# Hybrid diffusion layer on eight cores: the gated rows are scaled by one GpSimd product, early transfers and all instruction orders are written anew

## The chip, the cores and the metric

The kernel runs on all eight cores of one Trainium2 chip. Each core works alone on one element of the batch; no data goes between cores. The metric is the device time in microseconds (us) of the slowest core, as the median of several runs. TensorE, VectorE, ScalarE, GpSimd and SyncE are called PE, DVE, ACT, POOL and SP in the profile. Each has one program that it runs in order.

## The reference, cut to what matters

```python
# per batch element: x (2048, 1024), ctx (256, 1024), one layer, all f32 in and out
ada = silu(c) @ w_ada + b_ada            # six vectors of 1024: shift, scale, gate, twice
h   = rmsnorm(x) * (1 + scale) + shift   # the same for ctx, with c_ctx
u   = h @ w_in                           # columns: q, k, v, o, gates (mLSTM), q, k, v (attention)
q_m, k_m = silu(conv3(q, k))             # 4 heads of 128
hid = mlstm_forward(...) + mlstm_backward(...)          # states start from ctx
y_m = hid * rsqrt(mean(hid * hid) + EPS) * gain * sigmoid(o)   # per head: "gated rows"
y_a = window_attention(rope(q), rope(k), v, context keys, sink)
x   = x + gate_a * (concat(y_m, y_a) @ w_out)
x   = x + gate_f * (gelu(conv3(a)) * val) @ w_down      # a, val = rmsnorm'(x) @ w_up, D_FF = 2816
out = rmsnorm(x)
```

## The kernel before, in words

Tokens are worked on in tiles of 128: 16 latent tiles and 2 context tiles. Weights come from HBM as f32 and are cast to bf16 by the transfers that POOL issues; x, the rotary table and small tables stay f32 and are issued by SP, as are all transposing transfers.

**Orders.** The work of each engine is a string with one letter per step (`PE_PLAN`, `ACT_PLAN`, `DVE_PLAN`, `POOL_PLAN`, `SP_PLAN`; in PE's each letter is followed by the PSUM bank). `taken` walks the string, and each letter takes the next item of its stage from the lists in `NO`. The strings fix only the order; semaphores fix the times. `PT_PLAN` names the buffer of each attention block.

**First stage (0 to some 140 us).** POOL issues the two f32 blocks of `w_ada` for scale and shift (`wada`, eight transfers), `wkvg`, `wq4`, `wq5`, `wqa`, `wq6`, `wq7`, and then, as the plan's first letter `A`, the first block `adst` of the rest of `w_ada`; `C` issues `wq0` to `wq3` once both products with `wada` are done. SP loads x tiles into three buffers `xbuf` (L1458): the first waits for the first half of `wada` (`d_ada1`), the others for the normalised tile three earlier. ACT squares a tile with a sum (`sq`, L778), POOL makes the reciprocal root (`pow`, L1292 and L1295), ACT scales it (`xn`, L783), PE transposes it (`tr`, L571), ACT and DVE apply scale and shift out of PSUM (`mod`, L796 and L1029) into `hxT`. Then PE multiplies with `wkvg` (`kvg`), `wqa` (`qa`) and `wq` (`conv`); all products with K = 1024 are in the helper `mm8` (L538). Rotation on DVE (`kr`, `qr`, L1513 and L1515) needs the table `ropet`, loaded in four parts between the x tiles, then POOL adds, then SP issues a transposing transfer.

**Middle (140 to 330 us).** Convolutions, v and o projections, attention, and the forward chain of states go side by side.

**Gated rows (337 to 460 us).** Tiles run from 15 down to 0. For each, PE makes scores (`S`), the forward and backward products (`hf`, `hb`) and the next backward state (`bkt`, `bst`); POOL weights v (`vwb`, `vwf`, L1392 and L1399) and decays the state (`bdec`, L1402). ACT scales the forward product into `hsum` (L897), DVE adds the backward one (L1185). Then ACT squares `hsum` into `hsq` (`hq`, L911); POOL multiplies `hsum` by the gated gain `og` in place (L1409); DVE sums `hsq` per head (`red`, L1198); POOL adds EPS (L1414) and takes the power -0.5 (L1417, `hp`); ACT multiplies each head of `hsum` by its factor into `ytm` (`y`, L919, four instructions); SP issues the transposing transfer to `ymT` (L1496); PE multiplies with `wout` (`out`), DVE adds to x (L1204), ACT and POOL normalise (L929, L1422, L1425, L933), PE transposes (`tr2`), and the first three channel blocks of the up projection (`upa`, `upv`, steps u and w) begin. There is one `ytm`, two `hsum` and three `ymT`.

**Channel mixer (460 us to the end).** PE goes through up products (`u`, `w`) and down products (`d`, L735) without a gap; ACT, DVE and POOL work between them, and the last tiles are normalised and stored after the last product.

## Time and profile before

| what | value |
|---|---|
| time, median of 3 runs | 933.09 us (931.23 to 933.82) |
| the profiled execution's own time | 938.34 us |
| its span on the slowest core (core 4) | 936.7 us |
| spans of the eight cores | 921.4 to 936.7 us |
| PE busy | 828.5 us (88%) |
| DVE, ACT, POOL busy | 595.8, 470.4, 366.4 us |
| transfers | 74.22 MB in 67849 packets |

A busy share says little where stages differ: the idle time of PE must be read stage by stage, with what ended it. The views give times from the start of the span; a number behind L is the line in the kernel.

### The profile page before, as it was taken

The numbers are of one execution on the slowest core, as the hardware profiler recorded it, in microseconds if no ns is written. First come the engines' busy times: TensorE is split into PE (matmuls) and PEld (weight loads), VectorE is DVE, ScalarE is ACT, GpSimd is POOL, SyncE is SP. The second block draws the span as 40 slices with busy tenths as digits, with TensorE's granted clock in tenths as the row PEclk, the third lists the DMA queues.
The fourth block names the chain that finished last, engine by engine and source line by source line (L and its number), as shares of the span: only waits on it lengthen the run. The fifth ranks groups of instructions, "written<-read, shape, count | busy, mean of one in ns | idle before, by whom it ended". The sixth has DMA issues, their size and how long they took to land.

```text
span 936.7 us, 17644 instructions; the slowest of 8 cores (921.4 to 936.7 us)
## 1 busy us (share of the span) xinstructions
PE 828.5 (88%) x5658; PEld 450.7 (48%) x5658; DVE 595.8 (64%) x1180; ACT 470.4 (50%) x826; POOL 366.4 (39%) x450
## 2 busy tenths in 40 slices
PE   0267998999999748789999999999999999999996
PEld 0135564545554435455555544555445554555442
DVE  0035686878758598779766555556656556666667
ACT  0457747676866747898783411233213331224553
POOL 4224575677335659787330430061000240001334
PEclk9987998999999969999999999999999999999998
DMA  9998657198760563323574211152101611000223
GB/s 139 210 211 172 152 74 114 22 116 100 84 59 7 79 127 89 87 63 108 115 123 85 45 23 24 23 91 45 23 0 24 110 25 23 1 1 12 90 113 157
DMA packets 67849, 74.22 MB, mean 79 GB/s; under 512 B 32176, under 2 KB 51632, under 8 KB 67760
## 3 DMA queue, kind: packets, MB, share of 16 engines
q0 software_dynamic: 29696, 37.79, 27.6%
q1 hardware_dynamic: 38064, 35.32, 14.9%
q8 instruction: 47, 0.77, 0.3%
q14 instruction: 42, 0.34, 0.1%
HBM read 95.60 MB, written 8.39 MB: 111 GB/s over the span
## 4 chain that ended last, share of the span: by engine, by line
PE 77%; DMA 9%; DVE 5%; issue 4%; ACT 3%; POOL 2%; SPq 1%; POOLq 0%; DVEq 0%; ACTq 0%
PE pp L538 53%; PE pp L735 16%; PE pp L616 2%; PE pp L629 2%; DMA wada<-w_ada 2%; DMA ropet<-rope 2%; DMA xbuf<-ctx 1%; DMA adst<-w_ada 1%; DMA xbuf<-x 1%; DMA x<-x 1%; DMA ymT<-ytm 1%; PE pp L571 1%; DVE sTm L1165 1%; ACT pT L849 1%; ACT xnb L783 1%
## 5 line engine op out<-in xcount | busy, mean ns | idle before, releaser
L538 PE MATMUL pp<-hxT,wub 128*128 128x410 bf16 (+3 forms) x1760 | 327.6, 344 | 1.4 <-ACT ktmb L887 1.0
L538 PEld LDWEIGHTS pp<-hxT,wub 128*128 128x128 bf16 x1760 | 173.4, 99 | 148.5 <-issue 8.6
L962 ACT ACTIVATE fac<-pp,ffcw 128x410 f32<-128x410 f32 (+1 forms) x110 | 75.8, 689 | 166.1 <-PE pp L538 164.7
L1231 DVE SCALAR_TENSOR_TENSOR fac<-pp,ffcw,fac 128x410 f32<-128x410 f32 (+2 forms) x110 | 70.7, 643 | 111.2 <-ACT fac L962 111.0
L969 ACT ACTIVATE fac<-fac 128x410 f32<-128x410 f32 (+1 forms) x110 | 59.5, 543 | 114.1 <-DVE fac L1242 113.9
L1262 DVE TENSOR_TENSOR x<-pp,x 128x512 f32<-128x512 f32 x128 | 87.7, 688 | 38.9 <-PE pp L735 37.7
L735 PE MATMUL pp<-wdb,qT 128*128 128x512 bf16 x384 | 104.8, 382 | 0.0
L1375 POOL DMA_DIRECT2D wub<-w_up x22 | 12.4, 564 | 201.7 <-PE pp L538 196.3
L735 PE MATMUL pp<-wdb,kT 128*128 128x512 bf16 x320 | 90.6, 381 | 0.0
L849 ACT ACTIVATE pT<-pp 128x1024 bf16<-128x1024 f32 x78 | 76.8, 1026 | 13.8 <-PE pp L616 13.1
L1242 DVE SCALAR_TENSOR_TENSOR fac<-pp,ffcw,fac 128x410 f32<-128x410 f32 (+1 forms) x110 | 69.9, 637 | 1.4
L538 PE MATMUL pp<-hxT,wq 128*128 128x414 bf16 (+2 forms) x320 | 62.5, 342 | 0.0
L735 PEld LDWEIGHTS pp<-wdb,qT 128*128 128x128 bf16 x384 | 37.7, 98 | 43.6 <-issue 2.6
L1429 POOL TENSOR_TENSOR wdb<-wdb,gfbc 128x1024 bf16<-128x1024 bf16 x22 | 46.5, 2139 | 19.3 <-ACT gfbc L949 10.1
L1383 POOL DMA_DIRECT2D wdb<-w_down x22 | 11.8, 562 | 95.5 <-PE pp L735 89.5
L735 PEld LDWEIGHTS pp<-wdb,kT 128*128 128x128 bf16 x320 | 31.2, 98 | 35.7 <-issue 3.4
L1255 DVE TENSOR_TENSOR qT<-fac,pp 128x410 bf16<-128x410 f32 (+1 forms) x60 | 34.6, 578 | 11.2 <-PE pp L538 7.2
L538 PEld LDWEIGHTS pp<-hxT,wq 128*128 128x128 bf16 x320 | 29.3, 98 | 25.2 <-issue 4.6
L538 PE MATMUL pp<-wout,ymT 128*128 128x512 bf16 x128 | 33.7, 387 | 8.1 <-ACT ktmb L887 1.9
L814 ACT ACTIVATE acc<-pp,qkcw 128x410 f32<-128x410 f32 (+2 forms) x44 | 29.6, 682 | 20.8 <-PE pp L538 20.1
L1255 DVE TENSOR_TENSOR kT<-fac,pp 128x410 bf16<-128x410 f32 (+1 forms) x50 | 29.0, 579 | 16.5 <-PE pp L538 11.1
L1066 DVE SCALAR_TENSOR_TENSOR acc<-pp,qkcw,acc 128x410 f32<-128x410 f32 (+3 forms) x44 | 27.2, 623 | 17.5 <-ACT acc L814 17.2
(190 smaller groups left out, 1392.0 us busy)
## 6 DMA issues: line engine op xcount, KB each, us to landing
wub<-w_up POOLq DMA_DIRECT2D x22, 512.0 KB, 5.3
adst<-w_ada POOLq DMA_DIRECT2D x16, 512.0 KB, 7.4
xbuf<-x SPq DMA_DIRECT2D x16, 512.0 KB, 8.8
x<-x SPq DMA_DIRECT2D x16, 512.0 KB, 3.8
out<-x SPq DMA_DIRECT2D x16, 512.0 KB, 2.6
wdb<-w_down POOLq DMA_DIRECT2D x22, 256.0 KB, 8.7
wada<-w_ada POOLq DMA_DIRECT2D x8, 512.0 KB, 18.0
wq<-w_qk POOLq DMA_DIRECT2D x8, 256.0 KB, 40.5
```

Of the source, the lines that this page charges most:

```text
L538: ins = e.matmul(ps1(b)[:, c0_:c0_ + n], lhs(k), rhs(k), start=(k == 0), stop=(k == KC - 1))
L735: ins = e.matmul(ps1(b), gT[c % 8][:, q_of(T)], wdb[c % 9][:, half * 512:(half + 1) * 512], start=(c == c0_), stop=(c == c1_ - 1))
L814: e.activation(acc[(n - 1) % 4][:, 0:o1 - o0], ps1(bank_of[("conv", i)])[:, o0 - i0:o1 - i0], AF.Identity, bias=qkcw[:, j, 3:4], scale=qkc ...
L849: e.activation(pT[pb][:].rearrange("p a c -> p (a c)"), ps2(bank_of[("slot", i)]), AF.Exp, scale=0.125).then_inc(a_exp, 1)
L962: e.activation(fac[f][:, 0:o1 - o0], ps1(bank_of[("upa", i)])[:, o0 - i0:o1 - i0], AF.Identity, bias=ffcw[:, c, 3:4], scale=ffcw[:, c, 1:2 ...
L969: e.activation(fac[f][:, 0:o1 - o0], fac[f][:, 0:o1 - o0], AF.Gelu_apprx_tanh).then_inc(a_gelu, 1)
L1066: e.scalar_tensor_tensor(ac[:, s:m], ps1(bank_of[("conv", i)])[:, o0 - i0 - 1 + s:o1 - i0 - 1], qkcw[:, j, 0:1], ac[:, s:m], ALU.mult, ALU ...
L1231: e.scalar_tensor_tensor(ac[:, s:m], ps1(bank_of[("upa", i)])[:, o0 - i0 - 1 + s:o1 - i0 - 1], ffcw[:, c, 0:1], ac[:, s:m], ALU.mult, ALU. ...
L1242: e.scalar_tensor_tensor(ac[:, 0:m], ps1(bank_of[("upa", i)])[:, o0 - i0 + 1:o0 - i0 + 1 + m], ffcw[:, c, 2:3], ac[:, 0:m], ALU.mult, ALU. ...
L1255: e.tensor_tensor(gT[c % 8][:, o0:o1], fac[fac_of(n)][:, 0:m], ps1(bank_of[("upv", i)])[:, 0:m], ALU.mult).then_inc(v_g, 1)
L1262: e.tensor_tensor(xs, ps1(bank_of[("down", i)]), xs, ALU.add).then_inc(v_down, 1)
L1429: e.tensor_tensor(wdb[i % 9][:], wdb[i % 9][:], gfbc[:], ALU.mult).then_inc(g_wdb, 1)
```

## The change

The four ACT instructions of step `y` become one POOL `tensor_tensor` with the factors broadcast along each head. `ytm` gets a second buffer, in the place of `gainh`, so the product waits for the transposing transfer of two tiles earlier instead of one. The addition of EPS leaves `hp`: `hsq` gets a 129th column per head that holds EPS, written once by POOL (step `eps`), and the sum over the row takes it in.

In the first stage x has four buffers (the fourth in the place of `Cst`, whose memset moves behind the last `xn`), and the first x load waits for nothing. The rotary table is stored once per tile row and once for all columns (17 x 64 numbers instead of 16 x 128 per partition) and loaded by one transfer, third in SP's order. `wqa` is laid out in rows of four K blocks and the rest of `w_ada` in contiguous blocks of 256 columns. All five orders are new: in POOL's the first `A` comes behind 53 steps instead of none, and `C` behind 20 instead of 7; in PE's both products with `wada` come first, then the transposes of the first two groups, then a convolution ahead of `kvg`.

```diff
@@ orders
 PE_PLAN = (
-    "a0t0t1a2k0k1t0t1k0k1c2c0q0t0t1t2t3q1q0k3k1k0q3k2t0t1q3q4k5q3q2c0c1c6t7k4t0t7t0c1c7q0q5k4k1s6q3q2s0t4s6t5t0t1s4s6k0q1q3k2"
+    "a0a0t1t0t2t0c2k3k0k1k4c5t6t7t3q3t7q6q7q5q3c2k6k7t1k0c5c3c6t1q7q4k2c1k2t0k7t5t4t0q5q0k3k6q4q2q5s0t7t6t3t4k0k1s6q4q2q5q4k2"
...
 ACT_PLAN = (
-    "xXxXxXtxkXktxxkXkcXxcCXCxxXXtxXxkxXkkXtxkxcXXxctXCcCcxckkxXxXCCkXksstsssCkkckckCkCgcckcgCCsgCsvssccCscCcssCcCsscCcCvsCcc"
+    "xXxxXxXXttxXxxXxcXXckkktCCxxXcXxxxkktkxXXXXcckkcCtCxxXXkxcxCkXXkkstCsCkkskscckcskCckCcgCscCCsvsgCsgcccsCssscCsCvcccCCssc"
...
 DVE_PLAN = (
-    "aatkktkkcCcDCqtttqqkkkqktqqcCctCtktcDqkccCCCqkqkDqOtttqkqmkqqkqckqcCkCkDcccCCgCDpDvmmKKcCcpCcDCcCmDcvCsmcKKcCsCDpcCcCvmm"
+    "aattkkkttctcCCqkDqqckqkqkCtkcqCqtttccCCkkDkkqqcCqtttqqkkqqqkmqkDckCckcDCCccCpDCDcmKvCgmDKcCpccCCmmvcsDccCCscKCCpDcOvCmsK"
...
 POOL_PLAN = (
-    "A11QxxxCxkkxkxkxDxxqxqxkkxqxxqkxkqDxqxqxkqkDqqDkqqkvqqkkqDkqDkoVAV111111111111DDVsDVsDAAsVVsDAVsADsVADAVsDAssVADVADAVsDA"
+    "xxxxxxxQxk1kkxqkxqqDCxxxxkkqqkkDxxqqxxqqkkDqqqkqvqkkDAAqk1kkDoDcqVDVV11sDDsDVA11AssVV1DAsDVVAsA1sDDs1AAVVsDAADsV1AAsV1AA"
...
 SP_PLAN = (
-    "xxxxrxxkxkkxxrkxxxqxxqkkxqxqkkxrxqkkqrlqkqkqqkqqkqqkkqkqpkppppppppppppppp1yy1y1y1y1y11yy11yy1y1y1y11y1yy1FZZZZZZZZZZZZZZ"
+    "xxrxxxxxxkxkxxkxqxxkqqkkxxkkqxxqkqkqlqqkkqqqkqkkkkkpqqqpppppppppppppppy11yyy11y1y1y11yy11yy1y1y11yy1y1FZZZZZZZZZZZZZZZZ"
...
-    ropet = at("ropet", [128, NT, 2, 64], F32, R0)
+    ropet = at("ropet", [128, NT + 1, 64], F32, R0)
...
-    xbuf = [at("xbuf%d" % i, [128, D], F32, R3 + 4096 * i) for i in range(3)]
+    xbuf = [at("xbuf%d" % i, [128, D], F32, R3 + 4096 * i if i < 3 else CST_AT) for i in range(NXB)]
...
-    hsq = at("hsq", [128, 4, 128], F32, R4)
-    ytm = at("ytm", [128, 512], BF16, R4 + 2048)
+    hsq = at("hsq", [128, 4, 129], F32, R4)
+    ytm = [at("ytm%d" % i, [128, 512], BF16, a) for i, a in enumerate((R4 + 2080, GAIN_AT))]
...
@@ scalar
-            elif stage == "y":
-                n = NO["hb"][i]
-                if n > 1:
-                    w.wait_ge(d_ymT[(n - 2) % 3], 16 * ((n - 2) // 3 + 1))
-                w.wait_ge(g_og, n)
-                w.wait_ge(g_hp, n)
-                for h in range(4):
-                    ins = e.activation(ytm[:, h * 128:(h + 1) * 128], hsum[(n - 1) % 2][:, h, :], AF.Copy, scale=fsm[:, (n - 1) % 4, 3, h:h + 1])
-                ins.then_inc(a_y, 1)
@@ gpsimd
-        e.dma_start(out=wqa[:], in_=wqa_d.rearrange("k p n -> p k n")).then_inc(d_wqa, 16)
+        e.dma_start(out=wqa[:].rearrange("p (a k) n -> p a k n", a=2), in_=wqa_d.rearrange("a p k n -> p a k n")).then_inc(d_wqa, 16)
...
-                e.dma_start(out=adst[i % 2][:], in_=wada_d[q][:, :, qu * 256:(qu + 1) * 256]).then_inc(d_adst[i % 2], 16)
+                e.dma_start(out=adst[i % 2][:], in_=wadar_d[q - 2][qu]).then_inc(d_adst[i % 2], 16)
...
+            elif stage == "y":
+                n = NO["hb"][i]
+                if n == 2:
+                    w.wait_ge(v_og, NT)
+                if n > 2:
+                    w.wait_ge(d_ymT[(n - 3) % 3], 16 * ((n - 3) // 3 + 1))
+                w.wait_ge(g_og, n)
+                w.wait_ge(g_hp, n)
+                e.tensor_tensor(ytm[(n - 1) % 2][:].rearrange("p (h d) -> p h d", h=4), hsum[(n - 1) % 2][:],
+                                fsm[:, (n - 1) % 4, 3, :].unsqueeze(2).to_broadcast([128, 4, 128]), ALU.mult).then_inc(g_y, 1)
+            elif stage == "eps":
+                w.wait_ge(v_cout, len(cv_dve))
+                w.wait_ge(g_cout, len(cv_pool))
+                e.memset(hsq[:, :, 128:129], EPS).then_inc(g_eps, 1)
             elif stage == "hp":
...
-                e.tensor_scalar(fsm[:, fi, 3, :], fsm[:, fi, 2, :], EPS, None, ALU.add).then_inc(g_own, 1)
-                own += 1
-                w.wait_ge(g_own, own)
-                e.tensor_tensor(fsm[:, fi, 3, :], fsm[:, fi, 3, :], nhalf[:], ALU.pow).then_inc(g_hp, 1)
+                e.tensor_tensor(fsm[:, fi, 3, :], fsm[:, fi, 2, :], nhalf[:], ALU.pow).then_inc(g_hp, 1)
@@ sync
-                if n == 1:
-                    w.wait_ge(d_ada1, 64)
-                if n > 3:
-                    w.wait_ge(a_xn, n - 3)
-                e.dma_start(out=xbuf[(n - 1) % 3][:], in_=ctx_v[i] if i < NCT else x_v[i - NCT]).then_inc(d_x[(n - 1) % 3], 16)
+                if n > NXB:
+                    w.wait_ge(a_xn, n - NXB)
+                e.dma_start(out=xbuf[(n - 1) % NXB][:], in_=ctx_v[i] if i < NCT else x_v[i - NCT]).then_inc(d_x[(n - 1) % NXB], 16)
             elif stage == "rope":
-                w.wait_ge(a_xn, 3 * i + 1)
-                e.dma_start(out=ropet[:, 4 * i:4 * i + 4, :, :], in_=rope_d[:, 4 * i:4 * i + 4, :, :]).then_inc(d_rope[i], 16)
+                e.dma_start(out=ropet[:], in_=rope_d).then_inc(d_rope, 16)
...
-                e.dma_start_transpose(out=ymT[(n - 1) % 3][:], in_=ytm[:]).then_inc(d_ymT[(n - 1) % 3], 16)
+                e.dma_start_transpose(out=ymT[(n - 1) % 3][:], in_=ytm[(n - 1) % 2][:]).then_inc(d_ymT[(n - 1) % 3], 16)
```

Waits that named `a_y` (L919's semaphore) name `g_y`: the forward product into `hsum` two tiles later, `sf` four tiles later, and the last weight loads. The rotation on DVE reads the table through a strided slice, with as many elements as before.

## Rows read from the trace of the kernel before

**Rows 1.** Busy time per stretch, core 4: length, PE, PEld, DVE, ACT, POOL, clock, DMA share, GB/s.
```profile
0.00:45.60 45.60, 5.39 (x145) 5.32 (x145) 3.20 (x15) 10.57 (x16) 15.21 (x35) 1.00 0.97 174
45.60:80.00 34.40, 20.11 (x108) 12.37 (x109) 11.06 (x34) 20.17 (x34) 9.92 (x19) 0.77 1.12 208
80.00:320.00 240.00, 227.47 (x1986) 124.79 (x1984) 174.65 (x369) 165.07 (x254) 138.74 (x165) 0.97 0.59 81
320.00:346.30 26.30, 12.68 (x197) 9.69 (x198) 21.79 (x41) 14.80 (x25) 14.42 (x15) 0.82 0.80 142
346.30:457.70 111.40, 93.08 (x746) 55.60 (x744) 92.02 (x248) 92.78 (x220) 86.81 (x109) 0.96 0.36 95
457.70:927.40 469.70, 469.70 (x2484) 242.90 (x2482) 288.46 (x474) 165.04 (x279) 98.03 (x106) 0.97 0.24 50
927.40:936.70 9.30, 0.04 (x1) 0.00 (x0) 4.59 (x5) 2.02 (x4) 3.24 (x4) 0.69 0.54 221
```

**Rows 2.** Timeline of PE, 38 to 80 us: start, length, step, idle time before it.
```profile
40.38 1.89 PE L550 MATMUL pp<-sc,wada 128*128 128x2 bf16 x64
45.60 0.61 PE L538 MATMUL pp<-wkvg,hxT 128*128 128x272 bf16 x2 [3.33 <-ACT hxT L796]
57.53 2.95 PE L538 MATMUL pp<-hxT,wq 128*128 128x412 bf16 x16
64.88 3.57 PE L538 MATMUL pp<-wqa,hxT 128*128 128x512 bf16 x8 [4.40 <-DVE acc L1077]
75.30 3.57 PE L571 MATMUL pp<-identb,xnb 128*128 128x128 bf16 x32 [6.85 <-ACT xnb L783]
```

**Rows 3.** Who PE and ACT (20 to 120 us) waited for: total us, times, longest.
```profile
PE pp L571 <- ACT xnb L783: 24.9, 4, 16.4
PE pp L550 <- DMA wada<-w_ada: 20.4, 1, 20.4
ACT xnb L778 <- DMA xbuf<-x: 33.4, 6, 25.6
```

**Rows 4.** Timeline of SP's issues, 20 to 66 us (a length takes in waits between issues).
```profile
20.37 13.97 SPq L1458 DMA_DIRECT2D xbuf<-x  x4
51.91 7.56 SPq L1473 DMA_TRANSPOSE kaT<-krb  x2
```

**Rows 5.** Transfers of `wada` and `wqa`: the issues, and the time from issue to landing under each.
```profile
L1273 POOL DMA_DIRECT2D wada<-w_ada x8: 536/563/774, 1.6 to 5.5; - x8
DMA to landing us min/median/max: 8.7/18.0/31.0
...
L1278 POOL DMA_DIRECT2D wqa<-w_qa x1: 987/987/987, 7.6 to 7.6; - x1
DMA to landing us min/median/max: 54.3/54.3/54.3
```

**Rows 6.** Busy time per early stretch, core 4, columns as in rows 1.
```profile
2.00:20.00 18.00, 0.00 (x0) 0.00 (x0) 1.09 (x5) 1.50 (x2) 9.95 (x21) 1.00 1.00 148
20.00:36.50 16.50, 1.85 (x64) 1.79 (x64) 0.17 (x1) 3.44 (x5) 0.90 (x3) 1.00 1.02 210
62.00:80.00 18.00, 8.28 (x44) 4.92 (x45) 5.78 (x12) 9.92 (x16) 5.96 (x10) 0.56 1.14 217
```

**Rows 7.** Groups by line, 346.3 to 457.7 us (L1324: 120 to 340; L919: 330 to 460).
```profile
L1409 POOL TENSOR_TENSOR hsum<-hsum,og 128x512 f32<-128x512 f32 x16 | 19.5, 1221 | 3.5 <-ACT hsq L911 3.5
L1402 POOL TENSOR_TENSOR Cst<-Cst,gd 128x516 f32<-128x516 f32 x14 | 14.7, 1048 | 6.2 <-DVE Cst L1194 6.2
L1414 POOL TENSOR_SCALAR fsm<-fsm 128x4 f32<-128x4 f32 x14 | 3.2, 232 | 1.2
L1324 POOL TENSOR_TENSOR qrb<-rt,rt 128x512 bf16<-128x512 f32 x8 | 10.0, 1267 | 3.0 <-DMA ya<-qrb 3.0
L919 ACT ACTIVATE ytm<-hsum,fsm 128x128 bf16<-128x128 f32 x60 | 19.2, 396 | 3.9 <-POOL hsum L1409 2.0 <-POOL fsm L1417 1.7
```

**Rows 8.** Timeline of POOL: the first product of a tile's `hsum` with `og`.
```profile
346.27 2.12 POOL L1409 TENSOR_TENSOR hsum<-hsum,og 128x512 f32<-128x512 f32 x1
```

More of the change, by code:

```diff
@@ L782, in scalar @@
                 w.wait_ge(g_pow, n)
[L783 removed]
+                e.activation(xnb[(n - 1) % 8][:], xbuf[(n - 1) % NXB][:], AF.Copy, scale=stat[:, 1, i:i + 1]).then_inc(a_xn, 1)
             elif stage == "mod":
@@ L1281, in gpsimd @@
         e.memset(va1[:, :, :, 64:65], 1.0).then_inc(g_sets, 1)
-        e.memset(Cst[:], 0.0).then_inc(g_sets, 1)
         own = 1
@@ L1295, in gpsimd @@
                 e.tensor_tensor(stat[:, 1, i:i + 1], stat[:, 1, i:i + 1], nhalf[:, 0:1], ALU.pow).then_inc(g_pow, 1)
+            elif stage == "cst":
+                w.wait_ge(a_xn, NTT)
+                e.memset(Cst[:], 0.0).then_inc(g_sets, 1)
             elif stage == "l_wq":
@@ L1562, in _rope_table @@
     inv = 10000.0 ** (-np.arange(16, dtype=np.float64) / 16)
[L1563 to L1569 removed]
+    tab = np.zeros((128, NT + 1, 4, 16), np.float64)
+    for t in range(NT + 1):
+        ang = (row.reshape(NT, 128)[t] if t < NT else col[:128])[:, None] * inv
+        tab[:, t, 0], tab[:, t, 1], tab[:, t, 2], tab[:, t, 3] = np.cos(ang), np.cos(ang), -np.sin(ang), np.sin(ang)
+    return np.ascontiguousarray(tab.reshape(128, NT + 1, 64)).astype(np.float32)
 def _consts():
```

124 lines of the change are left out of this document (60 added, 64 removed).

## The prediction

> **What bounds the kernel now.** I read the span by stages first [rows 1]. From 457.7 to 927.4 us PE is busy for the whole 469.7 us; nothing that DVE, ACT, POOL or a transfer gains there can show, and 9.3 us of final work follow. All that the change can save lies in PE's idle time ahead of 457.7 us. It is 45.6 - 5.4 = 40.2 us before the first projection, 34.4 - 20.1 = 14.3 us up to 80 us, 240 - 227.5 = 12.5 us from 80 to 320, 26.3 - 12.7 = 13.6 us in the passage to the gated rows, and 111.4 - 93.1 = 18.3 us within them. The span is 936.7 us and the profiled execution took 938.3 us, so 1.6 us lie around it; the median of the runs is 933.1 us, 5.2 us less. I make the sum as a difference and take it from both.
>
> The second view is who waited. The largest wait behind the weights is for normalised x tiles: 24.9 us in four waits [rows 3]. PE's timeline places it: the transposes at 75.3 us came 6.85 us late, and the product with `wqa` before them 4.4 us late [rows 2]. ACT in turn waited 33.4 us for x transfers [rows 3]. SP's issues say why: four x loads took from 20.37 to 34.34 us to go out, because the first waited for half of `wada`, and later ones stand behind transposes that took 7.56 us in SP's queue [rows 4]. The transfers are full all this time: a share of 1.00 to 1.14 in the early stretches [rows 6].
>
> **Early part of the change.** Four x tiles and the table now go out in the first microseconds, and four more as buffers come free, so eight tiles (4.2 MB) and 0.56 MB of table are asked for while `wada` loads. Before, the four x loads and a quarter of the table (0.26 MB) went out by 35 us, and about 2 MB of this had moved when the last `wada` landed, at 5.5 + 31.0 = 36.5 us [rows 5]. Some 2.5 to 2.8 MB are new ahead of it. What that costs has two ends. At the pace of the second stretch, 210 GB/s, 2.7 MB take 13 us if they displace `wada` byte for byte. The other end is nothing: the second half of `wada` came in 36.5 - 20.4 = 16.1 us beside x loads, the first in 20.4 - 1.6 = 18.8 us with none [rows 2, 5], and the stretch with both moved 210 GB/s against 148 [rows 6]. I take 6 us, the middle: the second row is the nearer one, but eight tiles are more than it shows.
>
> First 1.9 us for the product of the second half with the vector [rows 2], then DVE's modulation and ACT's scaling follow as before. PE's order now wants a convolution before `kvg`, thus `wq4`, which is queued behind `wkvg`. By the same transfers I estimate its landing before at 47 us (0.8 MB behind 36.5 us, at the pace above with the x share taken off), and so 53 us now. That is 7.4 us after the 45.6 us of the first projection before. But two groups of tiles are transposed by then (32 transposes, 3.57 us at 75.3 us) and both products with `wada` made (2 x 1.89 us) [rows 2]: 7 us of work against 5.4. Idle until then: 53 - 7 = 46 us, 5.8 us more than 40.2.
>
> Behind it, the 14.3 us of waits mostly go. The x tiles five to eight are in their buffers, and ACT needs for each what it needed before, so they are ready while PE works through one convolution, four `kvg` products and another convolution: some 13 us, until about 66 us. `wqa` landed at 7.6 + 54.3 = 61.9 us [rows 5]; 6 us of delay and some gain from its longer rows leave it ahead of PE. What is late next is then ACT, which still has ten tiles to square and scale between its scalings for `hxT`; I leave 2 us of waits. Saved: 14.3 - 2 = 12.3 us. PE's clock is the next term. From 62 to 80 us it was granted 0.56 of full speed in the mean, near its lower level of 1.2 GHz (0.5), in the stretch that holds the long pauses, with 8.3 us busy [rows 6]; without those pauses I take 2.5 us of it back (bounds 0 and 8.3 x 0.44 = 3.7). Sum of the early part: -12.3 - 2.5 + 5.8 = -9 us. Its ends: with 13 us of delay, 7 us worse (-2); with none, 6 us better (-15).
>
> The Trainium skill speaks against this part. "DMA: Bandwidth & Descriptors", section "Queues, rings and completion order", says that each transfer engine takes turns between the queues that have work, packet by packet. Taken strictly, x from SP's queue takes half of the engines from POOL's queue of weights, and that is the end with 13 us; by that rule the early part gives the -2 us. The pace of 148 without and 210 GB/s with x beside it speaks for a cost below that.
>
> Removed with it: an `adst` block of 0.5 MB in the full stretch (the first `A` comes behind 53 steps) and half of the table. I count nothing for them beyond the 6 us; they are part of why I don't take 13. The memset of `Cst` moves behind the last `xn` on POOL, about 1.2 us before any state is there; hidden by the convolutions, 1.2 us if not. The waits for `adst` in the later stretch were single ones; the contiguous layout hides nothing that shows.
>
> **The gated rows.** ACT loses four instructions per tile, 60 of them 19.2 us [rows 7]; it was busy 92.8 of 111.4 us and falls to about 73 [rows 1]. POOL loses the EPS step, 14 x 0.232 = 3.2 us, 3.7 us for 16. It gains 16 products of 128x512, f32 times a broadcast f32, written as bf16. No row shows just this. Below it is `bdec` with a broadcast factor, 1.05 us; above it the rotary sum with the same kinds, 1.27 us, and the `og` product, 1.22 us; the one stretched to 2.12 us is rare [rows 7, 8]. I take 1.2 us, 19.2 us in all (ends 16.8 and 20.3). POOL goes from 86.8 to 86.8 - 3.7 + 19.2 = 102.3 us of 111.4 us: 92%, more than any engine has now. PE and DVE stay at 93 and 92 us. So POOL becomes the engine with the least slack. Its queue now has `y` ahead of the next tile's `vwb`, `bdec` and `og`, and PE's `hb` and `bst` wait for those. The chain of one tile gets shorter: the EPS step (0.23 us) goes, 1.28 us of ACT become 1.2 us, and the second `ytm` takes away the wait for the last transpose. Against each other I take +2 us for the stage. Its ends: -5 us, where ACT was what held the 18.3 us of idle; +15 us, below.
>
> The passage from 320 to 346 us, the stretch from 80 to 320 us, and the tail get new orders with the same instructions. Their idle of 13.6, 12.5 and 9.3 us has no cause that the change names; I count 0, with 3 us either way for the orders. The DVE sum over 516 instead of 512 elements and the one memset for EPS cost nothing: DVE is at 92 of 111 us.
>
> **Sum:** -9 + 2 + 0 = -7 us. Profiled execution 938.3 - 7 = 931.3 us; median 933.1 - 7 = 926 us.
>
> **Rivals.**
> 1. *POOL holds the gated rows up (slower).* POOL had 111.4 - 86.8 = 24.6 us of waits in that stage. If they stay, because each is for a result of another engine in the same loop (6.2 us for DVE's state, 3.5 us for ACT's square [rows 7]), the stage needs 102.3 + 24.6 = 126.9 us: +15.5 us. With -9 early this is +6.5 us, 939.5 us. It decides as soon as more than 9.1 + 9 = 18 us of the waits remain. For it: a queue run in order. Against it: those waits exist because POOL was early, and an engine that falls behind waits less.
> 2. *The weights pay for the early x (same).* 13 us of delay instead of 6: early part -2, gated rows +2, 933 us. For it: the share is 1.00 already [rows 6]. Against: the paces above.
> 3. *The stage gains as well.* ACT at 92.8 us was as full as PE; relieved, with two `ytm`, stage and passage give 7 us in place of taking 2: 933.1 - 9 - 7 = 917 us. For it: ACT had waits of its own for POOL only of 3.9 us and was near full; against it: POOL at 92%.
>
> That the change doesn't do what it says can hardly be: the product, the buffers and the waits are all in the diff.
>
> **How the numbers follow.** Forecast 0.46, rival 1 0.18, rival 2 0.17, rival 3 0.19. Within 0.3% (2.8 us) is what a measurement of this kernel can't tell from no change. The forecast's own range, 921 to 932, lies mostly below 930.3 us; a twentieth falls in between. Faster 0.43 + 0.19 = 0.62; same 0.17 + 0.03 = 0.20; slower 0.18. The range goes from 917 (rival 3) to 937 us, where most of rival 1 is left out. Cases of both signs share the chance, so the own range of the likeliest is the one to hold the reasoning to.
>
> **What would show each step.** In the changed trace: the last `wada` lands at about 42 us (36.5 if x is free, 49 if it displaces byte for byte); the first projection starts at 53 us; PE's idle time after it up to 80 us is 2 to 4 us, and the waits for `xnb` are nearly gone; idle up to 80 us is 48 us instead of 54.5. The new product takes 1.05 to 1.27 us on POOL, POOL is above 90% between the first and last `og` product, and their distance is 111 to 115 us. The down and up products still leave no gap from 460 us on; a gap there would mean that the new orders of the long last stage cost, which I hold for nothing. Wrong would be: a first projection after 58 us, or more than 120 us for the gated rows.

## The result and the profile after

The changed kernel takes **930.0 us** (median of 19 runs, 927.3 us the lowest) against 933.1 us (19 runs) for the kernel before, measured on the same chip. The ratio is 0.9969, with a 95% interval of 0.9957 to 0.9981: faster, by 3.1 us. Forecast was 926.0 us, 7.1 us faster. The sign was right, and less than half of the size came.

The profiled execution took 930.0 us, with a span of 928.5 us on its slowest core, core 3. Spans differ by over 11 us between cores of one execution:

```profile
core 0: 919.9 us, clock 0.971
...
core 3: 928.5 us, clock 0.967
...
core 5: 917.0 us, clock 0.975
```

The time is that of the slowest core, so a single profile says little about a few us. Steadier figures are used below. One is the mean of the eight spans over all compared runs of a kernel: 925.0 us before, 923.9 us after. In some executions two or more cores are granted a clock of 0.94 or less where the others have 0.97, and the time is some 10 us or more longer; the mean spans and the stage times below leave these out, while the recorded ratios of all_old_orders, pool_product_only, x_waits_ada and y_on_act still hold one to three of them each, so for these four the mean span decides. Another figure is PE's idle time per stretch as the mean of the eight cores of the profiled execution (columns: length of the stretch minus PE's busy time, in us). The stretches are fixed in time, so where the changed kernel is ahead they hold later work than before:

```
stretch, us   0-45.6  45.6-80  80-140  140-320  320-346  346-458  458-905
before          40.0     15.1     3.9     11.3     12.7     18.4      0.5
after           39.4      7.6     7.6     13.5     11.9     13.3      2.7
```

Busy time of the changed kernel by stage, core 3, columns as in [rows 1]:

```profile
0.00:45.60 45.60, 5.99 (x150) 5.73 (x151) 2.43 (x14) 11.21 (x16) 11.53 (x28) 1.00 0.98 188
45.60:80.00 34.40, 27.18 (x149) 15.81 (x147) 13.99 (x43) 19.79 (x35) 9.29 (x20) 0.85 0.78 167
80.00:320.00 240.00, 219.56 (x2000) 121.61 (x1997) 175.94 (x368) 167.77 (x259) 141.03 (x174) 0.99 0.53 85
320.00:346.30 26.30, 15.08 (x164) 12.56 (x165) 22.55 (x43) 10.45 (x21) 17.22 (x17) 0.57 0.55 99
346.30:457.70 111.40, 95.90 (x738) 56.43 (x736) 89.42 (x238) 75.87 (x160) 94.71 (x106) 0.93 0.36 93
```

Against [rows 1], the second line has PE busy 27.2 instead of 20.1 us. In the last line ACT fell from 92.8 to 75.9 us and POOL rose from 86.8 to 94.7. The passage, line four, was granted 0.57 of full speed where it had 0.82.

PE's timeline of the changed kernel, 41 to 67 us, answers to [rows 2]:

```profile
41.25 1.85 PE L552 MATMUL pp<-sc,wada 128*128 128x2 bf16 x64 [17.79 <-DMA wada<-w_ada]
...
49.19 2.90 PE L540 MATMUL pp<-hxT,wq 128*128 128x412 bf16 x8 [1.73 <-DVE hxT L1022]
51.89 5.00 PE L540 MATMUL pp<-wkvg,hxT 128*128 128x272 bf16 x32
56.73 1.56 PE L540 MATMUL pp<-hxT,wq 128*128 128x412 bf16 x8
61.95 2.72 PE L573 MATMUL pp<-identb,xnb 128*128 128x128 bf16 x24 [3.67 <-ACT xnb L785]
66.08 3.57 PE L540 MATMUL pp<-wqa,hxT 128*128 128x512 bf16 x8 [1.42 <-DVE hxT L1022]
```

Its waits between 40 and 140 us answer to [rows 3] (the last two rows are the longest of what is left behind the wait for `wada`):

```profile
PE pp L552 <- DMA wada<-w_ada: 17.8, 1, 17.8
PE pp L573 <- ACT xnb L785: 3.9, 2, 3.7
PE pp L573 <- DVE rt L1519: 3.5, 1, 3.5
```

Eight x loads are out by 45.3 us, the first at 3.39 instead of 20.37 us. SP's issues (compare [rows 4]):

```profile
3.39 1.93 SPq L1463 DMA_DIRECT2D xbuf<-x  x2
6.03 39.26 SPq L1463 DMA_DIRECT2D xbuf<-x  x6
```

The issues and landings of `wada` (compare [rows 5]):

```profile
L1267 POOL DMA_DIRECT2D wada<-w_ada x8: 552/578/778, 1.6 to 5.5; - x8
...
DMA to landing us min/median/max: 8.5/20.4/35.6
```

And POOL's groups among the gated rows, 346.3 to 457.7 us (compare [rows 7]; L1414 is the new product):

```profile
L1405 POOL TENSOR_TENSOR hsum<-hsum,og 128x512 f32<-128x512 f32 x15 | 17.4, 1158 | 3.5 <-ACT hsq L913 3.5
L1414 POOL TENSOR_TENSOR ytm<-hsum,fsm 128x512 bf16<-128x512 f32 x15 | 16.6, 1105 | 0.8 <-POOL hsum L1405 0.4
```

The steadiest figure follows one piece of work: where POOL's first product of `hsum` with `og` starts, and how long it takes from there to the end of PE's last matmul. This stage holds nearly all of the gated rows and the whole channel mixer. These are means over the eight cores of each profiled execution (over four for the 571.5 us of before, over six for the 346.0 us of all_old_orders); the kernels are those of the next section:

```
kernel               first og product   from it to PE's last matmul
before                    345.9              571.5
pool_product_only         344.7              576.0
product_two_buffers       345.2              575.6
all_old_orders            346.0              572.1
first_new_orders          338.6              571.6
after                     338.8              572.1
both_cut                  337.4              572.0
y_quarter                 338.4              571.6
one_buffer                334.5              571.5
```

Between single cores the first column differs by some 10 us within a kernel. The last differs by up to 3 us where the later orders are new, and by up to 5 us where they are those of before, so its means are good to about 1 us.

### The profile page after: what moved, and what is told of

Its sections match the earlier page's. It is cut to its first block, busy times and chain, and to the rows that moved or that the text cites. A ratio compares the mean times of both kernels' runs of the same rounds, so it can differ in the third digit from the quotient of the medians.

```text
span 928.5 us, 17508 instructions; the slowest of 8 cores (917.0 to 928.5 us)
## 1 busy us (share of the span) xinstructions
PE 819.9 (88%) x5658; PEld 450.4 (49%) x5658; DVE 593.1 (64%) x1180; ACT 448.4 (48%) x762; POOL 379.6 (41%) x451
## 3 DMA queue, kind: packets, MB, share of 16 engines
q0 software_dynamic: 14592, 37.79, 25.3%
## 4 chain that ended last, share of the span: by engine, by line
PE 67%; DMA 12%; issue 6%; DVE 5%; POOL 5%; ACT 2%; SPq 1%; POOLq 0%; DVEq 0%; ACTq 0%
PE pp L540 45%; PE pp L737 15%; DMA xbuf<-x 5%; DMA ya<-qrb 3%; DMA ymT<-ytm 2%; DMA kaT<-krb 2%; PE pp L631 1%; PE pp L618 1%; POOL qrb L1320 1%; DVE pT L1083 1%; ACT pT L851 1%; POOL vwc L1395 1%; PE pp L560 1%; DVE hxT L1022 0%; DMA x<-x 0%
## 5 line engine op out<-in xcount | busy, mean ns | idle before, releaser
L540 PE MATMUL pp<-hxT,wub 128*128 128x410 bf16 (+3 forms) x1760 | 314.8, 337 | 1.6 <-DVE x L1256 1.4
L540 PEld LDWEIGHTS pp<-hxT,wub 128*128 128x128 bf16 x1760 | 171.0, 98 | 139.9 <-issue 5.5
L1256 DVE TENSOR_TENSOR x<-pp,x 128x512 f32<-128x512 f32 x128 | 85.1, 686 | 45.8 <-PE pp L737 45.4
L1236 DVE SCALAR_TENSOR_TENSOR fac<-pp,ffcw,fac 128x410 f32<-128x410 f32 (+1 forms) x110 | 67.5, 637 | 1.1
L552 PE MATMUL pp<-sc,wada 128*128 128x2 bf16 x128 | 3.7, 165 | 39.4 <-DMA wada<-w_ada 39.4
L780 ACT ACTIVATE xnb<-xbuf 128x1024 bf16<-128x1024 f32 x18 | 19.0, 1055 | 35.2 <-DMA xbuf<-x 34.8
```

The lines of the kernel that those rows point to most:

```text
L540: ins = e.matmul(ps1(b)[:, c0_:c0_ + n], lhs(k), rhs(k), start=(k == 0), stop=(k == KC - 1))
L780: e.activation(xnb[(n - 1) % 8][:], xbuf[(n - 1) % NXB][:], AF.Square, scale=1.0 / 32.0, accum_out=stat[:, 0, i:i + 1]).then_inc(a_sq, 1)
L1236: e.scalar_tensor_tensor(ac[:, 0:m], ps1(bank_of[("upa", i)])[:, o0 - i0 + 1:o0 - i0 + 1 + m], ffcw[:, c, 2:3], ac[:, 0:m], ALU.mult, ALU. ...
L1256: e.tensor_tensor(xs, ps1(bank_of[("down", i)]), xs, ALU.add).then_inc(v_down, 1)
```

## The experiments

Each kernel was timed beside the kernel before. "Mean span" is over the cores and the compared runs. The three without a ratio were run once.

```
kernel               median us  ratio to before, 95%     mean span
before                 933.1                               925.0
after                  930.0    0.9969 (0.9957-0.9981)     923.9
mixer_old_orders       934.6    1.0023 (1.0005-1.0041)     928.1
first_new_orders       930.5    0.9978 (0.9956-0.9999)     922.3
all_old_orders         951.3    1.0108 (1.0037-1.0178)     929.8
pool_product_only      946.5    1.0102 (1.0062-1.0142)     930.1
product_two_buffers    941.0    1.0081 (1.0059-1.0103)     930.4
x_waits_ada            939.0    1.0063 (1.0028-1.0098)     928.9
y_on_act               973.1    1.0440 (1.0391-1.0488)     962.3
ada_cut                931.3    0.9955 (0.9927-0.9984)     922.1
wqa_cut                923.8    one run                    917.5
adar_rows              928.0    one run                    922.3
adar_2kb               928.1    one run                    923.0
both_cut               924.3    0.9922 (0.9905-0.9939)     918.1
kvg_cut                926.8    0.9950 (0.9934-0.9967)     920.0
y_quarter              924.3    0.9900 (0.9879-0.9920)     916.4
one_buffer             923.3    0.9891 (0.9870-0.9913)     916.0
```

### Is the gain given back in the later orders?

**mixer_old_orders**, the changed kernel with the written orders of before in the last stage (up and down products):

```diff
-PE_PLAN, step 431 on: "u5w6u4R2w1w0u2u6u7u3w5u0..."
+PE_PLAN, step 431 on: "w7u2w6u3w6u2w6u3w6u2w6u3..."
...
```

> The changed kernel, with the steps of the channel mixer and of the last normalisation in the order of the kernel before on all five engines; all else as changed. Theory 'given back': the changed kernel is some 8 us ahead when the last product with wout is done (medians of four cores: 472 against 464 us) and loses some 5 us of it behind that, 3 in PE's long stage and 2 to 3 between PE's last product and the end. Then this kernel takes 924 to 926 us, ratio to before 0.990 to 0.993, and its time from the last product to the end falls from about 12.5 to 10 us. Rival 'clock': the 8 us are an accident of the two profiled executions, and the new orders of the mixer cost nothing. Then it takes 930 us, ratio 0.997, like the changed kernel.

**first_new_orders**, with the orders of before from the gated rows on, and the new product right behind its inputs:

```diff
-PE_PLAN, step 288 on: "f2h6f0S2S3B4B6f4h6h0b3b2..."
+PE_PLAN, step 288 on: "h2S7f0B6b0f0B6b2h2f4S0h2..."
...
```

> The changed kernel's code (early transfers, product on POOL, EPS column, two ytm), its orders up to the gated rows, and from there the orders of the kernel before, with the POOL product put right behind the later of its two inputs. Theory 'given back': the first stages alone are worth 6 to 7 us and the old orders behind them lose nothing but what POOL costs in the gated rows (0 to 3 us): 926 to 929 us. Rival 'POOL holds up': the product in an order not made for it costs 5 to 15 us: 932 to 940 us. Rival 'clock': no gain at all, 933 us.

**all_old_orders**, with all of them:

```diff
-PE_PLAN: "a0a0t1t0t2t0c2k3k0k1k4c5..."
+PE_PLAN: "a0a0t0t1a2k0k1t0t1k0k1c2..."
...
```

> The changed kernel's code with all orders of the kernel before (the product on POOL right behind its inputs, one load of the rotary table where the first quarter stood). If the gain of the first stage comes from the early transfers themselves, 927 to 931 us; if it needs the new orders (PE's old order has transposes between the two products with wada, and adst and wq0 to wq3 early in POOL's queue), 932 to 936 us.

With every order of before the new transfers gain nothing ahead of the gated rows: 16.5 us of idle time from 45.6 to 80 us, where before has 15.1, and the first `og` product at 346.0 us against 345.9. (The mean span, 929.8 us, is 4.8 us over before; 2.9 us of this are the end of the program, told below.) With the new orders up to the gated rows the first `og` product comes at 338.6 us, and the mean span is 922.3 us, 7.5 us less. So the early gain needs the new orders of the first stages beside the transfers. Which of them, the convolution ahead of `kvg` in PE's or the later weight loads in POOL's, no run separates. With the new orders of the gated rows and of the last stage as well the mean span is 923.9 us; the two timed ratios, 0.9978 and 0.9969, can't be told apart, and from the first `og` product on the two kernels take 571.6 and 572.1 us. The new later orders thus neither earn nor cost anything that shows. mixer_old_orders says nothing on their worth by itself: it lost 4.2 us of mean span, and on core 3 there is one wait at the place where the two orders were joined that is longer than that.

```profile
PE pp L540 <- DVE fac L1236: 6.3, 1, 6.3
```

The theory that the missing 4 us are given back by the order of the last stage falls.

### The early x loads alone

**x_waits_ada**, the changed kernel with the wait put back that kept the first x load behind the first half of `wada`:

```diff
                 n = NO["x"][i]
+                if n == 1:
+                    w.wait_ge(d_ada1, 64)
                 if n > NXB:
```

> The changed kernel with the one wait put back that kept the first row-tile load behind the first four modulation weight loads; four buffers, one rope load and all orders stay. The step tested is the early part, forecast at 12.3 us less TensorE idle time up to 80 us less 5.8 us of a later start of the weights. If the early rows are the gain: the first square starts near 30 us instead of 21.7, weights land 3 to 5 us earlier, TensorE is idle 50 to 55 us up to 80 us instead of 46.8, and the kernel takes 4 to 8 us longer, 934 to 938 us. Rival (the later start of the weights ate what the rows gained): idle time up to 80 us stays within 1.5 us and the time within 1 us of 930.

The mean span rises by 5.0 us. The mean time of the same executions is 0.33% over before, which makes 0.64% or 5.9 us over after. The first square starts at 29.7 us on cores 1 and 3 instead of 21.7. The last product with `wada` starts at 38.3 instead of 42.8 us (mean of cores 0 to 3), so the early x loads do delay the weights by 4.5 us. PE's idle time up to 80 us is 52.4 us (mean of cores) instead of 47.0. So starting x early is worth 5 to 6 us net of the delay. Forecast for the whole early part was 9 us, but this run keeps its fourth buffer, the single table load and the new orders, so it measures the early start alone.

### The end of the program

The spans end 6.1 us after DVE's last instruction in every kernel with the changed code, whatever its orders, and 3.3 us after it in before and in pool_product_only. The trace's records there: SP's wait for the last output transfer is 0.6 us before the end in before, and 3.4 us before it in after (core 0). What ends in between is POOL's closing record, a DRAIN that starts when its last work is handed over. It lasts 5.82 us in before and 8.67 us in after, alike to 5 ns on all cores, and in both the span ends 0.23 us after it.

**ada_cut**, the changed kernel with the later modulation weights taken from slices of `w_ada` again:

```diff
-                e.dma_start(out=adst[i % 2][:], in_=wadar_d[q - 2][qu])
+                e.dma_start(out=adst[i % 2][:], in_=wada_d[q][:, :, qu * 256:(qu + 1) * 256])
```

> The changed kernel with the sixteen later modulation weight loads (adst) taken out of w_ada again, as slices of 1 KB rows, instead of from the re-cut w_adar. What is looked at is the end of the program. With the changed code, in every order of the work tried, the last GpSimd record (a DRAIN, begun when its last work is handed over) lasts 8.67 us and ends 3.1 us after the last output transfer has been awaited; with the code of before, and with that code plus the one product on GpSimd, it lasts 5.82 us and ends with that wait. Theory A (the length of the DRAIN hangs on the descriptors that GpSimd's transfers have made: 29,696 packets on its queue before, 14,592 after): with the old cut nearly all packets are back, the DRAIN lasts 5.8 us, DVE's end to the span's end is 3.2 instead of 6.1 us, and the kernel is 2.9 us faster than the changed one, about 927 us, ratio to before about 0.994. Theory B (it hangs on GpSimd's instructions: the epsilon column, the moved memset, the strided rope table): it stays at 8.67 us and the time at about 930 us.

The DRAIN is 5.81 us again. The last instruction of DVE on core 0, in the timelines of after and of ada_cut:

```profile
912.50 1.29 DVE L1260 SCALAR_TENSOR_TENSOR x<-x,stat,fnb 128x1024 f32<-128x1024 f32 x1 [0.53 <-POOL stat L1444]
```

```profile
918.81 1.28 DVE L1259 SCALAR_TENSOR_TENSOR x<-x,stat,fnb 128x1024 f32<-128x1024 f32 x1 [0.53 <-POOL stat L1443]
```

Core 0's span is 919.9 us in after (above); in ada_cut, from the view by core:

```profile
core 0: 923.4 us, clock 0.971
```

From DVE's end to the span's end it is 919.9 - 913.8 = 6.1 us in after, and 923.4 - 920.1 = 3.3 us in ada_cut. In the times themselves this is not resolved: the gain on after, 0.0014 in the ratio, is within its interval, and the mean span fell by 1.8 us.

**adar_rows** keeps the new input and cuts it in rows of 1 KB; **adar_2kb** in rows of 2 KB:

```diff
-    wadar_d = inp("w_adar", [4, 4, 128, KC, 256])
+    wadar_d = inp("w_adar", [4, 4, KC // 1, 128, 1, 256])
...
-    wadar_d = inp("w_adar", [4, 4, 128, KC, 256])
+    wadar_d = inp("w_adar", [4, 4, KC // 2, 128, 2, 256])
...
```

> The changed kernel with its separate input w_adar kept, but cut so that adst comes in rows of 1 KB: the packets of before with the tensors of after. Looked at is the closing GpSimd DRAIN alone. If it hangs on the packets: 5.8 us and DVE's end to the span's end 3.2 us. If on the extra input, or on the form of the issue: 8.67 us and 6.1 us.

> As adar_rows, in pieces of 2 KB: 20,736 packets on GpSimd's queue, between the 14,592 of after (DRAIN 8.67 us) and the 28,928 of the old cut (5.81 us). If the length falls with the packets in a straight line it is about 7.4 us; if it knows two lengths only, 5.8 or 8.7 us; if it follows the place of the last packet in a ring, it may be any value.

The DRAIN lasts 5.81 us with rows of 1 KB and 6.88 us with 2 KB, against 8.67 us with the one piece of 8 KB per partition. So it isn't the extra input, nor a choice of two values. Nor is it the count of packets on POOL's queue alone: wqa_cut, below, adds 768 packets to after's 14,592 and stays at 8.67 us, where the slope between 14,592 and 20,736 packets would give 8.45; before and ada_cut differ by 768 as well and both have 5.8. The length follows the cut of the sixteen `adst` loads. Why is open.

### The size of the pieces of `wqa`

**wqa_cut**, the changed kernel with `wqa` in 2 KB rows from eight blocks again:

```diff
-        e.dma_start(out=wqa[:].rearrange("p (a k) n -> p a k n", a=2), in_=wqa_d.rearrange("a p k n -> p a k n"))
+        e.dma_start(out=wqa[:], in_=wqa_d.rearrange("k p n -> p k n"))
```

> The changed kernel with wqa loaded in rows of 2 KB from eight blocks again, instead of in pieces of 8 KB from two. It adds about a thousand packets or fewer to GpSimd's queue. Theory A in its form by the count of packets: the closing DRAIN of GpSimd stays near 8.67 us (14,592 packets become at most some 15,600). Theory A in another form, by where in a ring of fixed size the last descriptor lies: it may change by any amount. Theory B (instructions): stays at 8.67 us. The landing of wqa, 60.2 us in the changed kernel, should not move by more than 2 us.

The closing DRAIN stayed, and the time was 6.2 us lower in that one run. `wqa` itself landed 53.8 instead of 52.6 us after its issue, 1.2 us later. What came earlier is x. ACT's squares of the seventh and eighth tiles, core 3, after and then wqa_cut:

```profile
57.99 1.06 ACT L780 ACTIVATE xnb<-xbuf 128x1024 bf16<-128x1024 f32 x1 [2.69 <-DMA xbuf<-x]
```

```profile
53.28 1.06 ACT L780 ACTIVATE xnb<-xbuf 128x1024 bf16<-128x1024 f32 x1 [0.43 <-DMA xbuf<-x]
...
55.38 1.04 ACT L780 ACTIVATE xnb<-xbuf 128x1024 bf16<-128x1024 f32 x1
```

In after the eighth tile is squared at 57.99, having waited for its transfer; in wqa_cut it is there at 55.38 with no wait. Other kernels repeat it: as means of the cores, the eighth square starts at 57.8 to 58.2 us in the seven kernels that have after's first stages unchanged, and at 54.8 to 55.5 us in the four that differ from them there only in `wqa`'s pieces of 2 KB. PE then, in wqa_cut:

```profile
59.31 1.50 PE L573 MATMUL pp<-identb,xnb 128*128 128x128 bf16 x24 [0.22 <-ACT xnb L785]
62.64 1.89 PE L540 MATMUL pp<-wqa,hxT 128*128 128x512 bf16 x8 [1.82 <-DVE hxT L1022]
```

The wait of 3.67 us for `xnb` is 0.22. The 24 transposes take 1.50 us instead of 2.72, and the stretch from 45.6 to 80 us was granted a clock of 1.00 (2.4 GHz) where after had 0.85:

```profile
45.60:80.00 34.40, 28.68 (x189) 16.98 (x187) 18.14 (x57) 24.93 (x46) 14.66 (x27) 1.00 0.92 198
```

The Trainium skill ("DMA: Bandwidth & Descriptors", section "Queues, rings and completion order") says that a transfer engine takes turns between the queues that have work, and changes only from one whole packet to the next. The runs agree in direction, if a larger piece makes a longer turn, which no run shows by itself: with pieces of 2 KB instead of 8 KB on POOL's queue, x rows of 4 KB on SP's queue come through 2.6 us sooner.

**both_cut** has both layouts of before, with all else of after; **kvg_cut** cuts `wkvg` too, from 8.7 KB in rows of 1.1 KB:

```diff
-        e.dma_start(out=wkvg[:], in_=wkvg_d)
+        e.dma_start(out=wkvg[:], in_=wkvg_d.rearrange("k p n -> p k n"))
```

> The changed kernel with both weight layouts of before: adst from slices of w_ada, and wqa in rows of 2 KB. The looks at the two layouts alone gave a closing GpSimd DRAIN of 5.8 instead of 8.7 us (adst) and, in one look, a last wqa product at 119 instead of 126 us on cores 0 to 3 (wqa). Theory A (the two costs are real and add): wqa's first product near 62.5 us instead of 66.2, its last near 119, the last wout product near 456 to 458 instead of 464, DVE's end to the span's end 3.2 us, and the time 8 to 11 us under the changed kernel: 919 to 922 us, ratio to before about 0.987. Theory B (the look at wqa was a good draw of the clock and the early order): only the 2.9 us of the end are gained, 926 to 928 us, and the last wqa product stays at 124 us or later.

> As both_cut, and wkvg too from eight blocks in rows of 1088 bytes instead of one piece of 8704 bytes per partition. If the row-tile loads lose to large pieces of weights that lie on the other queue (one piece of each in turn), the fourth to eighth row-tile land earlier, the squares that stood at 36.3, 41.3, 53.3 and 55.4 us start 1 to 3 us earlier, wkvg lands 1 to 5 us later than 45.8 us but before its first product at 51.9 us, and the kernel gains 0 to 3 us on both_cut. Rival (wkvg and the wq pieces behind it become late): the wait of the first convolution products for wq or wkvg grows by 2 us or more and the kernel is 1 to 4 us slower than both_cut.

both_cut takes 924.3 us, ratio 0.9922, **8.1 us under before**, and is clearly faster than both given kernels. Against ada_cut the mean span fell by 4.0 us and the ratio by 0.0033 (3.1 us): that is what wqa's piece size cost. It missed theory A's 919 to 922 us. kvg_cut does the same to one more weight and loses: 1.9 us of mean span against both_cut, and the intervals of the ratios don't overlap. The x tiles gain nothing (54.98 us for the eighth on core 3, 54.41 in both_cut), and the pieces behind `wkvg` are late:

```profile
PE pp L539 <- DMA wq<-w_qk: 5.2, 1, 5.2
```

In both_cut this wait is 2.4 us. The gain of wqa_cut thus doesn't carry over to every weight: here the small pieces made their own queue late and freed nothing on the other.

### The product on GpSimd

**pool_product_only**, the kernel before with the product on POOL, one buffer, the step with EPS kept; **product_two_buffers**, the same with two:

```diff
...
-                    ins = e.activation(ytm[:, h * 128:(h + 1) * 128], hsum[(n - 1) % 2][:, h, :], AF.Copy, scale=fsm[:, (n - 1) % 4, 3, h:h + 1])
+                e.tensor_tensor(ytm[:].rearrange("p (h d) -> p h d", h=4), hsum[(n - 1) % 2][:],
+                                fsm[:, (n - 1) % 4, 3, :].unsqueeze(2).to_broadcast([128, 4, 128]), ALU.mult).then_inc(a_y, 1)
```

> The kernel before, with only this changed: step y is one POOL product behind its two inputs in place of four ACT instructions (one ytm, EPS still added on POOL). POOL gets 16 x 1.2 = 19 us in the 111 us of the gated rows, on top of 87. Theory of the forecast: +0 to +4 us, 933 to 937 us. Rival 'POOL holds up': its 24.6 us of waits stay, +15 us or more, 948 us. Rival 'ACT held it up': 928 to 930 us.

> The kernel before with the product on GpSimd as in pool_product_only (ratio 1.010), and with two buffers for the gated rows; orders, transfers and the sum with epsilon stay those of before. If the single buffer made that kernel slow, this one comes back to 0 to 3 us over before, ratio 1.000 to 1.003. Rival (GpSimd's added time, or the place of the product ahead of the next states, makes it slow): ratio 1.008 to 1.012 as before.

In the orders of before the product alone costs 5.2 us of mean span, and with two buffers 5.3 (ratio 1.0081): the second buffer doesn't help there. From the first `og` product to PE's last matmul they take 4.5 and 4.1 us more than before. In the gated rows of pool_product_only ACT waits for POOL's state product, which stands behind the new one in POOL's queue:

```profile
ACT Cbx L905 <- POOL Cst L1393: 16.3, 8, 4.1
ACT Cbf L905 <- POOL Cst L1393: 8.1, 3, 4.2
```

In before the first of these was 2.6 us and the second was not among its waits. In the changed kernel, with POOL's queue reordered, they are 0.6 and 3.3 us. This is rival 1's mechanism. But the new order is not what makes the product cheap. all_old_orders and first_new_orders have the product and the orders of before in the gated rows and behind them, and take 572.1 and 571.6 us from the first `og` product to PE's last matmul, as before does, though ACT waits 12.6 us for the state product in first_new_orders (core 3). Core 4 of product_two_buffers and of all_old_orders, the `og` products and the last matmuls:

```profile
L1401 POOL TENSOR_TENSOR hsum<-hsum,og x16: 1154/1161/2118, 341.9 to 458.3; 128x512 f32<-128x512 f32 x16
L736 PE MATMUL pp<-wdb,kT x320: 377/379/379, 539.9 to 916.3; 128*128 128x512 bf16 x160
```

```profile
L1405 POOL TENSOR_TENSOR hsum<-hsum,og x16: 1142/1156/1175, 345.0 to 457.0; 128x512 f32<-128x512 f32 x16
L737 PE MATMUL pp<-wdb,kT x305: 377/379/379, 538.5 to 914.9; 128*128 128x512 bf16 x153
```

In these stages the two kernels have the same letters in all five orders, the same product and the same two buffers. What differs there is the EPS step, which product_two_buffers still has and all_old_orders has not; the early transfers differ too. So the 3.5 us between them point to that step, one more instruction of 0.23 us with a semaphore wait on POOL ahead of the power in every tile. No run takes it out alone.

**y_on_act**, the changed kernel with the four scalings back on ACT, ahead of the next states:

```diff
...
+                for h in range(4):
+                    ins = e.activation(ytm[(n - 1) % 2][:, h * 128:(h + 1) * 128], hsum[(n - 1) % 2][:, h, :], AF.Copy, scale=fsm[:, (n - 1) % 4, 3, h:h + 1])
+                ins.then_inc(g_y, 1)
```

> The changed kernel with the scaling of the gated rows back on ScalarE in four instructions, its two buffers, the epsilon column and all other orders kept; the product's place in GpSimd's order falls out and ScalarE's is ahead of the states that follow it. Forecast of this step was plus 2 us for the product on GpSimd. If that holds: GpSimd has some 19 us less work in the stretch of the mixer, ScalarE some 17 to 20 us more, and the last wout product comes 1 to 3 us earlier, the time 927 to 929. Rival (the orders were made for the product on GpSimd, and ScalarE, which the states wait for, becomes late): last wout product 2 to 6 us later, time 932 to 936.

The ratio of 1.044, 41 us, is far past both theories. The stage from the first `og` product to PE's last matmul takes 612.7 us. ACT's scaling stands ahead of work for the next tile; on core 3 POOL waits 25.9 us for DVE's state and PE 23.8 us for `ymT`, and the likely reading is that the loop of the tile closes over the scaling. It says that these orders leave ACT no place for the scaling where it was put, not what the product is worth.

**y_quarter**, both_cut with the product over one head of four; the other three heads' columns are zeros, so that part is left out. **one_buffer**, both_cut with one buffer for the gated rows:

```diff
-                e.tensor_tensor(ytm[(n - 1) % 2][:].rearrange("p (h d) -> p h d", h=4), hsum[(n - 1) % 2][:], ...
+                e.tensor_tensor(ytm[(n - 1) % 2][:, 0:128].rearrange("p (h d) -> p h d", h=1), hsum[(n - 1) % 2][:, 0:1, :], ...
```

```diff
-                    w.wait_ge(d_ymT[(n - 3) % 3], 16 * ((n - 3) // 3 + 1))
+                    w.wait_ge(d_ymT[(n - 2) % 3], 16 * ((n - 2) // 3 + 1))
...
-                e.tensor_tensor(ytm[(n - 1) % 2][:].rearrange("p (h d) -> p h d", h=4), hsum[(n - 1) % 2][:],
+                e.tensor_tensor(ytm[0][:].rearrange("p (h d) -> p h d", h=4), hsum[(n - 1) % 2][:],
...
```

> Base is both_cut (924.3 us, ratio 0.992). The product on GpSimd covers one head of four (128x128 instead of 128x512); the other heads' columns of the gated rows are zeros, so that part of the output is left out. The product took 1.04 us sixteen times; a quarter should take 0.3 to 0.4, so GpSimd has some 11 us less to do in the mixer. Forecast of the step was plus 2 us, by GpSimd being busy 9 tenths of that stretch. Theory A (GpSimd's duration there is on the path): the last wout product comes 2 to 6 us earlier and the kernel takes 918 to 922 us. Rival (its place in the order is what costs, or others end the waits): within 1 us of 924.

> Base is both_cut. The gated rows go through one buffer instead of two: from the second row on GpSimd's product waits until the transposed copy of the row before has landed (2.4 us from issue to landing, plus the issue). If the second buffer is what keeps GpSimd from standing still: a wait of 1 to 2 us ahead of many of the sixteen products, the last wout product 3 to 10 us later, time 927 to 934. Rival (the rows come 6 to 7 us apart in the mixer, so the copy has long landed): within 1 us of 924.

The short product takes 0.40 us, so POOL has sixteen times 0.64 = 10 us less to do:

```profile
L1415 POOL TENSOR_TENSOR ytm<-hsum,fsm 128x128 bf16<-128x128 f32 x15 | 6.0, 399 | 1.0 <-POOL hsum L1404 0.4
```

The kernel gains 1.7 us of mean span, 0.0022 in the ratio, with intervals that overlap; from the first `og` product to PE's last matmul it is 571.6 against 572.0 us. POOL's time there is thus worth at most a fifth of itself, and by the stage alone next to nothing. one_buffer, which takes no work from POOL, isn't slower: ratio 0.9891, mean span 2.1 us less. A difference of 2 us in mean span is therefore not a sure effect of the product's length. In the new orders the second buffer earns nothing. The intervals of both_cut and one_buffer overlap, so that one_buffer is the faster of the two stays open.

## Why the prediction was off, step by step

- **What bounds the kernel: right.** Nearly all that changed in PE's idle time lies ahead of the last stage. It isn't nothing there: from 457.7 to 905 us PE is idle for 2.7 us in after and 0.5 in before.
- **A misread row.** The prediction took the 24.9 us of waits for `xnb` in [rows 3] as lying behind the weights. Its longest, 16.4 us, ended at 38.7 us, ahead of the first projection and mostly while the second half of `wada` was still on its way. Only 8.5 us lay behind the weights, and the 4.4 us ahead of `wqa` in [rows 2] were a wait for DVE's `acc`, not for x. The wait in question, core 4 of before:

```profile
38.72 1.86 PE L571 MATMUL pp<-identb,xnb 128*128 128x128 bf16 x16 [16.44 <-ACT xnb L783]
```

- **The delay of the weights: right.** 6 us were taken; the last `wada` landed at 5.5 + 35.6 = 41.1 us (forecast 42), 4.6 us later than by [rows 5]. x_waits_ada gives 4.5 us. Displacement byte for byte, 13 us, didn't happen; rival 2 falls by this.
- **The first projection: too pessimistic.** 49.2 us, forecast 53. It is 3.6 us later than the 45.6 us in [rows 2], not 7.4.
- **The waits behind it: right in kind, smaller than forecast.** The waits for `xnb` went from 8.5 to 3.9 us. Behind the first projection, up to 80 us, PE is still idle for some 5 us (forecast 2 to 4). The two misses offset each other: idle time up to 80 us is 46.8 us on core 3 (forecast 48), and 47.0 us as the mean of cores against 55.1 before, 8.1 us less. The clock from 45.6 to 80 us rose from 0.76 to 0.88 in that mean.
- **From there to the gated rows: the step that failed first.** The early part was booked at -9 us and everything up to the gated rows at 0. Of what was gained by 80 us, part was lost again. Idle time is 3.7 us more from 80 to 140 us and 2.2 us more from 140 to 320. The first `og` product starts at 338.6 to 342.8 us in the seven kernels with after's first stages (mean 340.3), and at 344.7 to 345.9 us in the three with those of before (345.3): 5 us earlier, not 9. In the passage PE is granted 0.58 instead of 0.76 (means of cores); 14 us of work at these two clocks differ by 14 x (1 - 0.58/0.76) = 3.3 us, an estimate from those rows.
- **`wqa` and its longer rows, a term of that step.** They were booked as "some gain", and only their own landing was considered, which didn't matter. They cost 3 to 4 us through x, on the other queue; in the four kernels without them the first `og` product comes at 335.9 us in the mean, 4.4 us sooner. So with the layout of before the early part would have been worth the 9 us. The Trainium skill's rule of turns was in the prediction, used only for whether weights pay for x, and not asked for what a larger piece of weights does to x.
- **The new `adst` layout: the step that failed at the end.** It was held to hide "nothing that shows". It lengthened the closing DRAIN of POOL by 2.85 us, all of it at the end of the span. In the traces this term is the surest of all, the same on every core.
- **The gated rows: near in size, wrong in what makes it.** The product takes 1.04 to 1.11 us (forecast 1.05 to 1.27, taken as 1.2), and the first and last `og` products start 112 us apart (forecast 111 to 115), as in before. POOL is busy 88% of that time and not over 90%. Forecast was +2 us for the stage; from the first `og` product to PE's last matmul after takes 0.5 us more than before, less than single cores differ. But in the kernel of before the product costs 4 to 5 us there. The forecast counted the EPS step as 3.7 us of POOL's time and gave it no other worth; its absence is what the runs point to, and neither the orders nor the second buffer.
- **The tail of the last stage: right but for 2 us of waits,** those named in the first step.

Put together: 7.1 us were forecast and 3.1 came. In mean span the terms add up: -5.0 us to the first `og` product where -9 was forecast, +0.5 in the stage behind it where +2 was, and +2.9 at the end where 0 was make -1.6, with -1.1 measured (the timed ratio gives -2.9). Two terms put at a small gain or at nothing, the pieces of `wqa` and of `adst`, cost 6 to 7 us together; with both undone, both_cut gains 8.1 us by the medians, 7.3 by the ratio. That this is close to the forecast is in part luck: the first projection was taken too late and the waits behind it too short, and the product is cheap for another reason than the one given.

## What to carry to other kernels

When a weight's layout is changed to larger contiguous pieces, ask what the other queue moves at that moment: its rows may be the ones on the path. Take the gap between the last engine's end and the span's end in both traces; it is short, needs no model, and a layout used hundreds of us earlier can lengthen it. Work moved into another engine's queue isn't priced by its length: here the same product of 1.04 us, sixteen times, cost next to nothing in the kernels without the EPS step and 4 to 5 us in those with it. To price a stage in such a kernel, measure from its first instruction to its last on each core; stretches fixed in time shift when an earlier stage gets faster.

## What was not expected of the hardware

- POOL's closing DRAIN lasts 5.81, 6.88 or 8.67 us for `adst` pieces of 1, 2 or 8 KB in DRAM, the same on every core, and the span ends 0.23 us after it in before and in after.
- Pieces of 8 KB on one queue delayed 4 KB rows on the other by 2.6 us for the eighth tile on core 3; PE's clock from 45.6 to 80 us was granted 0.88 with the wait that followed and 1.00 without it (means of cores, after and wqa_cut).
- Products of 1.04 to 1.16 us on POOL took 1.99 to 2.12 us once in a while (2.02 us at 346.02 in after; the `og` product of 2.12 us in [rows 8]); no run shows why.
